# The two parts of the normalized activations at another place in SBUF

**Trace summary.** How to read it: one execution, slowest core, us unless ns; L and a number is a source line. 1 busy time by engine, 2 the same in 40 slices (tenths; PEclk the granted TensorE clock), 3 DMA queues, 4 the chain that set the end, 5 groups by cost and what they waited for, 6 DMA issues and landing times.

```text
span 2435.9 us, 39063 instructions
## 1 busy us (share of the span) xinstructions
PE 2311.3 (95%) x15356; PEld 2087.6 (86%) x15356; DVE 1639.4 (67%) x3158; ACT 1332.1 (55%) x2513; POOL 762.2 (31%) x388
## 2 busy tenths in 40 slices
PE   6878989999999999999997889899999999999999
PEld 5776888999999887888866888799999999888887
DVE  4564556977888566666548556666977888556665
ACT  3344445458888455544633345244458888554444
POOL 2000002887777000000610045101987777000000
PEclk8888999999999999999999999999999999999999
DMA  5322234665555566666432345254665555666664
GB/s 174 122 86 85 82 104 155 186 187 171 168 169 169 193 214 188 202 192 192 151 113 87 104 165 156 70 173 148 192 189 166 173 167 163 198 191 193 192 193 156
DMA packets 111821, 388.59 MB, mean 160 GB/s; under 512 B 13375, under 2 KB 16240, under 8 KB 111384
## 3 DMA queue, kind: packets, MB, share of 16 engines
q1 hardware_dynamic: 111640, 386.10, 50.8%
HBM read 382.89 MB, written 3.16 MB: 158 GB/s over the span
## 4 chain that ended last, share of the span: by engine, by line
PE 83%; DVE 9%; ACT 4%; DMA 1%; issue 1%; POOL 1%; SPq 0%; DVEq 0%; ACTq 0%; POOLq 0%
PE psum L370 24%; PE psum L372 23%; PE psum L371 23%; PE psum L2042 3%; PE psum L402 2%; POOL weight_parts L349 1%; DVE weight_parts L343 1%; ACT weight_parts L338 1%; PE psum L2759 1%; PE psum L3035 1%; PE psum L616 1%; PE psum L1029 1%; DMA weight_ring<-in_w_in 1%; PE psum L1468 1%; PE psum L1369 1%
## 5 line engine op out<-in xcount | busy, mean ns | idle before, releaser
L370 PE MATMUL psum<-acts_high,weight_parts 128*128 128x256 f32 x2872 | 815.6, 284 | 28.0 <-DVE weight_parts L343 12.4
L349 POOL TENSOR_TENSOR weight_parts<-weight_ring,weight_parts 128x1024 fp32r<-128x1024 f32 x276 | 670.4, 2439 | 451.5 <-ACT weight_parts L338 451.0
L371 PE MATMUL psum<-acts_low,weight_parts 128*128 128x256 f32 x2872 | 802.7, 279 | 0.0
L372 PE MATMUL psum<-acts_high,weight_parts 128*128 128x256 f32 x2872 | 802.5, 279 | 0.0
L338 ACT ACTIVATE weight_parts<-weight_ring 128x1024 fp32r<-128x1024 f32 x674 | 711.5, 1056 | 125.9 <-PE psum L372 62.9
L343 DVE TENSOR_TENSOR weight_parts<-weight_ring,weight_parts 128x1024 fp32r<-128x1024 f32 x398 | 488.6, 1229 | 299.2 <-ACT weight_parts L338 299.1
L370 PEld LDWEIGHTS psum<-acts_high,weight_parts 128*128 128x128 f32 x2872 | 547.6, 191 | 38.4 <-DVE weight_parts L343 14.0
L371 PEld LDWEIGHTS psum<-acts_low,weight_parts 128*128 128x128 f32 x2872 | 546.6, 190 | 1.4 <-issue 0.5
L372 PEld LDWEIGHTS psum<-acts_high,weight_parts 128*128 128x128 f32 x2872 | 546.6, 190 | 0.0
L370 PE MATMUL psum<-weight_parts,peer_coef 128*128 128x512 f32 x1024 | 404.4, 395 | 0.1
L372 PE MATMUL psum<-weight_parts,peer_coef 128*128 128x512 f32 x1024 | 401.5, 392 | 0.0
(11 more groups left out here) (426 smaller groups left out, 3012.0 us busy)
## 6 DMA issues: line engine op xcount, KB each, us to landing
weight_ring<-in_peer_down SPq DMA_DIRECT2D x128, 512.0 KB, 3.6
weight_ring<-in_peer_up SPq DMA_DIRECT2D x128, 512.0 KB, 4.2
weight_ring<-in_peer_u SPq DMA_DIRECT2D x128, 512.0 KB, 3.6
weight_ring<-in_peer_v SPq DMA_DIRECT2D x128, 512.0 KB, 3.5
weight_ring<-in_w_in SPq DMA_DIRECT2D x88, 512.0 KB, 3.6
weight_ring<-in_w_out SPq DMA_DIRECT2D x16, 512.0 KB, 3.5
weight_ring<-in_peer_w_q SPq DMA_DIRECT2D x16, 512.0 KB, 3.6
weight_ring<-in_w_in_v SPq DMA_DIRECT2D x10, 512.0 KB, 3.6
```

The lines of the kernel that those rows point to most:

```text
L349: q.e.tensor_tensor(self.low, self.ring, self.high.bitcast(F32), ALU.subtract).then_inc(*self.unit.ready.once())
L370: q.e.matmul(out, sh, mh, start=first, stop=False)
L371: q.e.matmul(out, sh, ml, start=False, stop=False)
L372: return q.e.matmul(out, sl, mh, start=False, stop=last)
```

**Starting point.**

| quantity | before |
|---|---|
| time, median of 3 runs | 2439.57 us (2438.18 to 2439.63) |
| time of the profiled execution | 2437.72 us |
| span of the profiled execution | 2435.9 us |
| PE busy | 2311.3 us (95%), 15356 matmuls |
| PEld (weight loads) busy | 2087.6 us (86%) |
| DVE busy | 1639.4 us (67%) |
| ACT busy | 1332.1 us (55%) |
| POOL busy | 762.2 us (31%) |
| share of PE in the chain that ended last | 83% |
| granted clock of TensorE, mean | 0.971 of full speed |
| traffic with HBM | 158 GB/s over the span |

**Task.**

```python
def peer_ffn(hn, wq, subkeys, down, up):
    q = (xt @ wq).reshape(N, H, 2, PEER_DKEY // 2)
    s = jnp.einsum('nhpd,hpkd->nhpk', q, subkeys)
    ...
    def chunk(args):
        xc, ec, gc = args
        u = down[ec]
        act = jax.nn.gelu(jnp.einsum('cd,chkd->chk', xc, u)) * gc
        return jnp.einsum('chk,chkd->cd', act, up[ec])
```

**Modification.** The allocation of the two activation parts (16384 bytes of a partition together) moves from behind the small tables to directly behind `gains`, the table of channel constants, which is 188 float32 (752 bytes) long. The parts then begin at 752 bytes modulo 1024, where they began at 404. The buffers between the old and the new place (`ident`, `ones`, `iota`, `some_block`, `masks`, `reset`, `both`, `gain_product`, `hg_lb`, `hg_one_minus`, `hg_t`) move up by 16384 bytes and keep their place modulo 1024. Everything else keeps its address, and no instruction is added, removed or reordered.

```diff
         work = c.sb("work", [P, KD, T])
         tmp = c.sb("tmp", [P, T])
         c.gains = c.sb("gains", [P, N_GAINS])
+        xn = Parts(*(c.sb(f"acts_{x}", [P, KD, T], dtype=F32R) for x in ("high", "low")))
         c.ident = c.sb("ident", [P, P])
         c.ones = c.sb("ones", [P, P])
         c.iota = c.sb("iota", [P, P])
@@
         c.lb, c.one_minus, at = (c.sb(n, [P, KD * w]) for n, w in (("hg_lb", 1), ("hg_one_minus", 1), ("hg_t", 2)))
-        xn = Parts(*(c.sb(f"acts_{x}", [P, KD, T], dtype=F32R) for x in ("high", "low")))
         xn.whole = work
```

**Predicted.** TensorE was taken as the bound where the change acts; its 8616 activation matmuls at 0 ns each summed to no change, with activation writes too few to count, giving 2439.5 us, range 2427 to 2455 us.

**Effect.** New time over old: 1.0145, so slower.

| quantity | before | after |
|---|---|---|
| time, median | 2439.60 us (4 runs, 2438.18 to 2443.34) | 2474.51 us (4 runs, 2473.79 to 2476.19) |
| span of the profiled execution | 2435.9 us | 2474.4 us |
| PE busy | 2311.3 us | 2354.0 us |
| PEld busy | 2087.6 us | 2131.8 us |
| DVE, ACT, POOL busy | 1639.4, 1332.1, 762.2 us | 1645.0, 1343.7, 760.6 us |

The kernel became slower by the ratio 1.0145 (95% interval 1.0131 to 1.0159), some 35 us. The instructions, their order and the granted clock (0.971 and 0.972) are the same.

A forecast was written before the change was run, and what follows sets the result against it.

The forecast's parts named there:

- TensorE is the bound: About 8616 matmuls with acts_high or acts_low moving: TensorE hardly idles, so each nanosecond per matmul is worth 8.6 us.
- The weight parts, aligned, are read no faster than the activations at 404: Activation matmuls: 0.45 ns a column aligned against 0.44 at 404, so moving to 752 changes 8616 x 0 ns.
- The weight parts lie at multiples of 1024: Premise on the weight parts, moving in the 512-column matmuls at 229 ns each, taken as the aligned case; no own size.
- The strongest way to slower: Activation matmuls slow at 752 as key tables at 808 do: 6.5 ns each, 56 us, 2495 us; slower overall 0.22.
- A collision with the writes of other engines: In SBUF, between TensorE's reads and other engines' writes: a few us either way; no chance of its own.

The follow-up runs named there:

- m1_pace: Kernel with all but TensorE's products taken out, 64 pairs of operand places visited twice, 144 matmuls each; 113.4 to 123.3 ns a matmul behind the first visit.
- e3_change_weights_64: Kernel with the change, weight parts and expert coefficients moved 64 bytes on, with fillers, making the distance 192 modulo 256; 2441.74 us, ratio 1.0015 to before.

**Why the prediction was wrong.**

The main cause, as far as the runs show it: the change moved the activations to another distance, modulo 256 bytes, from the weight parts, and in these runs the pace of the matmuls went with that distance. With TensorE alone (m1_pace) and both operands at multiples of 64 bytes, the four pairs of the table at distance 0 took 119.9 or 120.0 ns a matmul once the first visit was over, and the five at distance 192 took 113.4, 113.5 or 117.8. By the lists of the compiled programs the weight parts start at byte 13440, the activations at 67136 before and at 56192 after, all multiples of 64, so the change took the distance from 192 to 0. In the traces of the two kernels the 8616 matmuls went from mostly 113 ns (6483 distances of 115 ns or less) to mostly 120 ns (7291 of 119 to 122). Why a distance of 0 is slower is not shown. The distances between their starts in time add up to 1045.4 us before and 1084.5 us after, 39.1 us for a span that grew by 38.5 us. With the activations left where the change put them, modulo 256, and the weight parts moved by 64 bytes, so that the distance is 192 again, the kernel took 2441.74 us, against 2474.51 us with the change; with the activations of the kernel before left at their place modulo 256 and the weight parts moved to make the distance 0, it took 2477.44 us. With the activations allocated early as in the change, but 704 bytes further on, at distance 192, it took 2435.0 us.

Point by point (404 and 752 are the places of the activations before and after, modulo 1024, as the prediction had worked them out from the sizes of the buffers):

- "TensorE is the bound, so a nanosecond per matmul is worth 8.6 us": right in the main. The waits didn't grow (28.0 us before these matmuls, 25.1 after), and the 512-column matmuls, whose two operands kept their distance of 64, took 709.3 us by their starts in both kernels. But not every nanosecond reached the end: the pace itself went from a mean of 114.4 to 119.7 ns, which is 46 us, and some 7 us came back in the longer steps: 16.4 us above the pace, for 17.7, in those at a granted clock of 0.5, and 36.9 us, for 42.5, in the others.
- "The weight parts, aligned, are read no faster than the activations at 404; so 404 costs nothing, and 752 costs nothing either": this step failed. It put the term at 0 ns a matmul, and the trace shows 4.5 ns, waits included. It compared two forms that differ in both operands, 0.45 ns a column against 0.44, and took the agreement as a property of one operand. The comparison was of a pair at distance 64 with a pair at distance 192. And a finding that 404 was not slow said nothing on 752. m1_pace shows what was missed: with the moving operand fixed, moving the stationary one by 64 bytes takes the pace from 120.0 to 113.4 ns.
- "The weight parts lie at multiples of 1024": not so. By the list of the compiled program they start at 13440, 128 modulo 1024, and acts_high starts at 576 modulo 1024 before and 896 after, 448 and 768 from the weight parts (modulo 1024), not 404 and 752. This alone didn't spoil the forecast, which put every place at 0 ns, but the places worked out from sizes point the wrong way: in m1_pace the visits (404, 0) took 121.0 or 121.1 ns and (752, 0) 117.2, where the kernels' own pairs, (448, 0) and (768, 0), took 113.5 or 117.8 and 119.9 or 120.0.
- "The strongest way to slower: the place of the moving operand does matter, as the key tables' 120 ns hint, and costs 8616 x 6.5 = 56 us": the right side, by a cause that isn't the one found: with the moving operand's place the same, m1_pace took 120.0 ns with the stationary one at offset 0 and 113.4 at 64. That it pointed the right way is luck in part: the 120 ns of the key tables belong to a pair at distance 160, which no run tried alone. The size was too large (and 120 less 113.3 ns would be 6.7, not 6.5). It took 113 ns for the pace of all activation matmuls of before, but 1605 of them already ran at 116 to 118 ns, in stretches such as one at 455 to 457 us with 15 steps of 118 ns; 1045 stayed at 116 to 118 ns after; and the longer steps gave back 7 us. So the mean went from 121.3 to 125.9 ns (waits included), 4.5 ns a matmul. Those stretches were also the sign, in the trace of before, that one pair of places can have two paces.
- "A collision with the writes of other engines": its few us came from no row, and it isn't needed. With ACT and POOL at 0.00 and next to no transfers (m1_pace), the pairs of the two kernels give 113.5 or 117.8 and 120.0 ns, the same paces as in the kernels.

Two things stay open. The weight loads also took longer, 190 ns before and 193 after in the mean over the 8616; whether the reads of the two operands disturb each other, as theory B has it, and where they would meet, isn't shown. And the best mean pace of a visit with TensorE alone, each matmul with a new load of weights, is 113.4 ns at a granted clock of 1.00; whether a pace below that can be had, no run shows.

**What to carry to other kernels.**

Where TensorE is the bound and each matmul loads new weights, as here, try the address as a parameter (64 bytes were worth 120.0 against 113.4 ns a matmul in m1_pace, and 2474.51 against 2441.74 us in e3_change_weights_64): read the pace from the distance between starts in the timeline, not from the durations, and compare it across the kernel's pairs of operands. If one pair is slower, move one of the two buffers in steps of 64 bytes and time it again, and take the places from the compiled program's list of allocations, not by adding sizes. And a change that only reorders allocations isn't neutral: it cost 1.45% here with the same instructions in the same order.

**What the runs showed of the hardware that was not expected.**

- Of float32r matmuls of 128x256 with a new 128x128 stationary operand each, the mean pace of a visit at a granted clock of 1.00 was 113.4 to 123.3 ns behind the first visit, with only the two addresses and the order of the visits changed (m1_pace). With the stationary operand at offset 0 and the moving one at the offsets 0 to 960 in steps of 64, it repeated every 256 bytes: distance 0 gave 119.9 or 120.0, 64 gave 117.8, 128 gave 118.7, and 192 gave 117.8 in the first turn and 113.4 or 113.5 in the second.
- At distance 192 two paces were measured at the same addresses, with another visit ahead: 113.4 or 113.5 ns and 117.8, each for a whole visit of 144 matmuls with TensorE alone; in the kernel before, 117.8 ns held from 450 to 490 us and 113.3 or 113.4 from 500 to 740. It isn't the only such pair: the moving operand at offset 8 with the stationary one at 0 took 120.1 ns in one turn and 117.5 in the other. What makes it switch is not shown.
- A common shift of both operands by 4 bytes cost 6 ns a matmul (117.2 to 123.2), and distance 0 gave 120.0 ns with both at multiples of 64 bytes, but 118.3 with both at offset 752 and 122.2 or 123.2 with both at offset 404. So in these pairs, off multiples of 64 bytes, the distance alone doesn't give the pace.
